# Register reads of the block table moved on TensorE, and one form of the activation transposes for both block widths

### What does this kernel compute?

```python
def moe_ffn(h, router_w, router_b, w_gate, b_gate, w_up, b_up, w_down, b_down):
    ...
    logits = (tok @ router_w + router_b).astype(jnp.float32)
    top_logit, top_e = lax.top_k(logits, TOP_K)
    top_w = jax.nn.softmax(top_logit, axis=-1)
    ...
    def expert_block(args):
        e, idx = args
        xb = tok_pad[idx]
        g = jnp.minimum(xb @ w_gate[e] + b_gate[e], SWIGLU_LIMIT)
        u = jnp.clip(xb @ w_up[e] + b_up[e], -SWIGLU_LIMIT, SWIGLU_LIMIT)
        a = (u + 1.0) * (g * jax.nn.sigmoid(SWIGLU_ALPHA * g))
        return a @ w_down[e] + b_down[e]
    ...
    y = y.reshape(P, D) * slot_w[:, None].astype(y.dtype)
    out = jax.ops.segment_sum(y, slot_tok, num_segments=T + 1)[:T]
    return out.reshape(B, S, D)
```

### Which lines change?

TensorE's three table reads for this block move from ahead of the scatter to behind it. Its three reads for the next block move from behind the down projection, inside a condition, to ahead of it, behind the second part of the gather and outside the condition. The transposes of the activations have one form, all 128 partitions, for both widths, without a branch; the narrow down projection reads them at that form's stride. ScalarE's loop no longer reads the width and no longer branches on it: it always does the wide form of the sigmoid and of the copy. Upper rows that a narrow block doesn't fill are computed on and not read.

```diff
--- before.py
+++ after.py
@@ -571,21 +571,12 @@
                 with sc.If(lap * CHUNKS <= blocks):
                     with sc.Fori(lap, lap + LAP) as b:
                         with sc.If(b * CHUNKS <= blocks):
-                            narrow = sc.value_load(table[0:1, bass.ds(b + TN, 1)], min_val=0, max_val=1)
-                            with sc.If(narrow <= 0):
-                                sc.wait_ge(s["g"], b + 1)
-                                sc.activation(sg, g, ACT.Sigmoid, scale=ALPHA).then_inc(s["sg"], 1)
-                                sc.wait_ge(s["sT"], b + 1)
-                                sc.copy(selT, ps[4][:, 0:S]).then_inc(s["sTs"], 1)
-                                sc.wait_ge(s["aTt"], b + 1)
-                                sc.copy(actT, ps[5][:]).then_inc(s["aTe"], 1)
-                            with sc.If(narrow >= 1):
-                                sc.wait_ge(s["g"], b + 1)
-                                sc.activation(sg[0:SLOTS], g[0:SLOTS], ACT.Sigmoid, scale=ALPHA).then_inc(s["sg"], 1)
-                                sc.wait_ge(s["sT"], b + 1)
-                                sc.copy(selT, ps[4][:, 0:S]).then_inc(s["sTs"], 1)
-                                sc.wait_ge(s["aTt"], b + 1)
-                                sc.copy(actT[:, 0:S], ps[5][:, 0:S]).then_inc(s["aTe"], 1)
+                            sc.wait_ge(s["g"], b + 1)
+                            sc.activation(sg, g, ACT.Sigmoid, scale=ALPHA).then_inc(s["sg"], 1)
+                            sc.wait_ge(s["sT"], b + 1)
+                            sc.copy(selT, ps[4][:, 0:S]).then_inc(s["sTs"], 1)
+                            sc.wait_ge(s["aTt"], b + 1)
+                            sc.copy(actT, ps[5][:]).then_inc(s["aTe"], 1)
                             sc.wait_ge(s["gx"], b + 2)
                             sc.copy(xg, ps[6][:]).then_inc(s["gxs"], 1)
                             sc.wait_ge(s["used"], b * CHUNKS + CHUNKS)
@@ -991,7 +982,7 @@
             def down_narrow(c, w):
 
                 for j in range(4):
-                    at = SLOTS * j + NARROW * (c - 4)
+                    at = P * j + NARROW * (c - 4)
                     for hh in range(2):
                         q = 2 * hh + j % 2
                         m = pe.matmul(ps[7][NARROW * q:NARROW * q + NARROW, :], actT[:, at:at + NARROW],
@@ -1030,13 +1021,12 @@
                 with pe.If(lap * CHUNKS <= blocks):
                     with pe.Fori(lap, lap + LAP) as b:
                         with pe.If(b * CHUNKS <= blocks):
-
+                            with pe.If(b >= 1):
+                                pe.wait_ge(s["ye"], b * CHUNKS)
+                                scatter()
                             loaded = pe.value_load(table[0:1, bass.ds(b + TB, 1)], min_val=0, max_val=16 * NX)
                             turn_ = pe.value_load(table[0:1, bass.ds(b + TR, 1)], min_val=0, max_val=2)
                             narrow = pe.value_load(table[0:1, bass.ds(b + TN, 1)], min_val=0, max_val=1)
-                            with pe.If(b >= 1):
-                                pe.wait_ge(s["ye"], b * CHUNKS)
-                                scatter()
 
                             pe.wait_ge(s["sel"], b + 2)
                             pe.wait_ge(s["g"], b + 1)
@@ -1047,17 +1037,14 @@
                             gather(range(AHEAD))
 
                             pe.wait_ge(s["a"], b + 1)
-                            with pe.If(narrow >= 1):
-                                for j in range(4):
-                                    m = pe.transpose(ps[5][:, SLOTS * j:SLOTS * j + SLOTS], act[0:SLOTS, j:512:4],
-                                                     ident[0:SLOTS, 0:SLOTS])
-                                m.then_inc(s["aTt"], 1)
-                            with pe.If(narrow <= 0):
-                                for j in range(4):
-                                    m = pe.transpose(ps[5][:, P * j:P * j + P], act[:, j:512:4], ident)
-                                m.then_inc(s["aTt"], 1)
+                            for j in range(4):
+                                m = pe.transpose(ps[5][:, P * j:P * j + P], act[:, j:512:4], ident)
+                            m.then_inc(s["aTt"], 1)
 
                             gather(range(AHEAD, KD))
+                            loaded_ = pe.value_load(table[0:1, bass.ds(b + (TB + 1), 1)], min_val=0, max_val=16 * NX)
+                            turn_n = pe.value_load(table[0:1, bass.ds(b + (TR + 1), 1)], min_val=0, max_val=2)
+                            narrow_n = pe.value_load(table[0:1, bass.ds(b + (TN + 1), 1)], min_val=0, max_val=1)
                             pe.wait_ge(s["sTs"], b + 1)
                             pe.wait_ge(s["aTe"], b + 1)
                             with pe.If(narrow >= 1):
@@ -1075,9 +1062,6 @@
                                             down(c, wslot[slot_of(t, c)])
                                 pe.wait_ge(s["gxs"], b + 1)
                             with pe.If(b * CHUNKS + 1 <= blocks):
-                                loaded_ = pe.value_load(table[0:1, bass.ds(b + (TB + 1), 1)], min_val=0, max_val=16 * NX)
-                                turn_n = pe.value_load(table[0:1, bass.ds(b + (TR + 1), 1)], min_val=0, max_val=2)
-                                narrow_n = pe.value_load(table[0:1, bass.ds(b + (TN + 1), 1)], min_val=0, max_val=1)
                                 pe.wait_ge(s["gxs"], b + 2)
                                 pe.wait_ge(s["onehot"], b + 2)
                                 with pe.If(narrow_n >= 1):
```

### What does the profiler show before the change?

The page is one execution under the profiler, slowest core; times in us unless marked ns, Lnnn a source line. Parts: engine busy times, 40 slices in busy tenths (PEclk is TensorE's granted clock), DMA queues, the critical chain, the costliest instruction groups (busy, mean ns, idle before and its releaser), DMA issues.

```text
span 1159.7 us, 19326 instructions
## 1 busy us (share of the span) xinstructions
PE 956.0 (82%) x6682; PEld 425.2 (37%) x6683; DVE 248.8 (21%) x574; ACT 256.5 (22%) x393; POOL 30.7 (3%) x18
## 2 busy tenths in 40 slices
PE   6999999898987789899876666786666668999686
PEld 5667645333333233343332222232222223433232
DVE  2432765112121111211121111110101102111124
ACT  3113313113123111221221111121111111222114
POOL 0060102000000000000000000000000000000000
PEclk9999999999999899999998787898878879999899
DMA  9952235199999999999999999999999999999950
GB/s 329 379 224 74 96 145 218 46 407 429 429 390 428 428 429 428 429 429 374 426 427 431 427 429 429 427 430 427 429 430 427 430 427 428 431 427 428 429 220 37
DMA packets 40603, 420.65 MB, mean 363 GB/s; under 512 B 4935, under 2 KB 6248, under 8 KB 16776
## 3 DMA queue, kind: packets, MB, share of 16 engines
q1 hardware_dynamic: 40584, 420.38, 86.8%
HBM read 419.31 MB, written 1.05 MB: 362 GB/s over the span
## 4 chain that ended last, share of the span: by engine, by line
DMA 48%; PE 46%; issue 3%; DVE 2%; ACT 1%; SPq 0%; DVEq 0%; ACTq 0%
DMA ring<-in_w_up 46%; PE bank L970 8%; PE bank L986 6%; PE bank L655 6%; PE bank L1006 5%; PE bank L952 3%; PE bank L942 3%; PE bank L997 2%; PE bank L1122 2%; PE bank L822 2%; PE bank L645 1%; DMA ring<-in_w_down 1%; PE bank L704 1%; PE bank L794 1%; PE bank L1044 0%
## 5 line engine op out<-in xcount | busy, mean ns | idle before, releaser
L986 PE MATMUL bank<-ring,work 128*32 128x512 f32 x1600 | 231.8, 737 | 110.2 <-DMA ring<-in_w_up 108.7
L970 PE MATMUL bank<-ring,work 128*64 128x512 f32 x704 | 156.1, 595 | 12.5 <-DMA ring<-in_w_up 5.5
L986 PEld LDWEIGHTS bank<-ring,work 128*32 128x32 f32 x1600 | 65.4, 132 | 260.2 <-issue 259.5
L1475 DVE TENSOR_SCALAR work<-bank 64x512 f32<-64x512 f32 x25 | 17.1, 682 | 458.0 <-PE bank L986 458.0
L997 PE MATMUL bank<-ring,work 128*32 128x512 f32 x800 | 91.0, 595 | 3.4 <-issue 3.0
L952 PE MATMUL bank<-work 64*128 64x512 f32 x288 | 72.9, 624 | 23.4 <-issue 23.3
L970 PEld LDWEIGHTS bank<-ring,work 128*64 128x64 f32 x704 | 50.0, 137 | 110.3 <-issue 90.1
L584 ACT ACTIVATE work<-work 64x512 f32<-64x512 f32 x25 | 15.8, 630 | 335.7 <-DVE work L1476 335.7
L1006 PE MATMUL bank<-ring,work 128*64 128x512 f32 x352 | 78.0, 595 | 7.8 <-issue 6.9
L942 PE MATMUL bank<-small,work 128*128 128x64 bf16 x1776 | 73.0, 200 | 0.8 <-DVE small L1368 0.8
L655 PE MATMUL bank<-ring 128*128 128x256 f32 x320 | 72.0, 384 | 0.0
(11 more groups left out here) (269 smaller groups left out, 695.7 us busy)
## 6 DMA issues: line engine op xcount, KB each, us to landing
ring<-in_w_gate SPq DMA_DIRECT2D x62, 2048.0 KB, 28.8
ring<-in_w_up SPq DMA_DIRECT2D x62, 2048.0 KB, 29.2
ring<-in_w_down SPq DMA_DIRECT2D x62, 2048.0 KB, 29.2
ring<-in_w_in SPq DMA_DIRECT2D x6, 2048.0 KB, 15.0
ring<-in_w_out SPq DMA_DIRECT2D x1, 4096.0 KB, 17.2
ring<-in_w_ple_gate SPq DMA_DIRECT2D x2, 2048.0 KB, 30.7
h<-in_x SPq DMA_DIRECT2D x2, 512.0 KB, 4.3
ring<-in_dft SPq DMA_DIRECT2D x4, 256.0 KB, 10.3
```

The costliest lines, as they stand in the source:

```text
L970: m = pe.matmul(ps[bk][64 * hh:64 * hh + 64, :], xg[:, SLOTS * k:SLOTS * k + SLOTS], w[:, j, 512 * hh:512 * hh + 512], start=False, stop=k ...
L986: m = pe.matmul(ps[4][NARROW * q:NARROW * q + NARROW, :], xg[:, SLOTS * k:SLOTS * k + NARROW], (wg, wu)[q // 2][:, j, 512 * (q % 2):512 * ...
```

### How fast was the old version?

| | |
|---|---|
| median of 3 runs | 1162.12 us (1160.13 to 1163.61) |
| time of the profiled execution | 1161.61 us |
| its span | 1159.7 us |
| PE busy | 956.0 us (82%) |
| ACT busy | 256.5 us (22%) |
| DVE busy | 248.8 us (21%) |
| DMA moved | 420.65 MB, mean 363 GB/s |
| PE idle before the narrow gate and up matmuls (L986), for weights | 108.7 us |
| chain that ended last, by engine | DMA 48%; PE 46%; issue 3%; DVE 2%; ACT 1% |

### Did it help?

Run time went up by 1.8%.

The changed kernel takes 1183.09 us (median of 4 runs, 1182.35 to 1183.40) against 1161.87 us: ratio 1.0179, interval 1.0164 to 1.0195. It is 21.2 us slower.

A forecast was written before the change was run, and what follows sets the result against it. Weights and PE were taken to bound the expert loop in turns. Narrow blocks 3.0 us less, wide blocks 1.2 us more, last block 0.6 us more: 1.2 us less in sum, so 1161.0 us, range 1157.5 to 1164.5.

The forecast's parts named there:

- the price of the reads: Expert loop on PE: three register reads estimated at 0.6 us from idle gaps, since no row times a read.
- The rows that the price was read from: Narrow block: 1.60 us idle PE before scatter, 1.08 behind down projection; wide: none behind it, 0.72 ahead.
- two stretches: 224 to 340 and 447 to 577 us: PE holds the chain, about five wide and six narrow blocks.
- the 1.6 us gap ahead of a narrow block's scatter: Idle PE of 1.60 us holding three reads; moving them behind the scatter was to save 0.6 us per narrow block.
- 0.6 us more ahead of the last down projection: Last block, behind the last weights: the 0.32 us gap ahead of its down projection grows 0.6 us by the reads.
- The strongest way to the slower side: Reads nearer 1 us a group, exposed ahead of every down projection: some 11 us, about 1168 us; slower 0.10.

### Why was the prediction wrong?

The prediction said 1161.0 us, no change, and the kernel took 1183.1 us. The main cause is one part of the change: TensorE's three register reads for the next block, moved from behind the down projection to ahead of it. With this move alone the kernel before went from 1161.95 to 1199.46 us; with this move alone taken back the changed kernel took 1156.92 us, 26 us less than with it.

The step that failed first is the price of the reads. The prediction took three of them for 0.6 us, and 0.6 us more ahead of each down projection. They cost at least three times that: the chain of waits of the changed kernel, and then that with only these reads put back, show the gap of the same wide block with three reads and with none:

```profile
247.94 2.82 issue
250.75 8.78 PE bank L997 x32
```

```profile
245.72 0.97 issue
246.69 7.09 PE bank L997 x32
```

The gap grew by 1.85 us for three reads, 0.62 us a read on average ((2.82 - 0.97) / 3), and the average is too low for a read by itself. With one read ahead of the down projection and two behind it, the gap of another wide block was 1.00 us, against 0.67 with none ahead and 2.52 with all three: the first read adds 0.33 us and the other two 0.76 us each. Behind a narrow down projection the gap fell from 1.12 to 0.32 us when one of three reads was taken away from there, 0.80 us. So one read takes some 0.8 us. Why the first adds only 0.33 us ahead of the down projection, no row tells. The Trainium skill, "DMA: Bandwidth & Descriptors", section "Latency and other measured facts", states a floor of about 600 ns for `tensor_load`. If that is what a register read becomes here, which no trace of this case shows, the 0.76 and 0.80 us lie above the floor and agree with it.

The rows that the price was read from were read the wrong way. A wide block showed no idle PE behind its down projection, where three reads stood, and a narrow one showed 1.08 us. Both are what is left of the reads once queued matmuls have covered the rest, so they are lower bounds and no price. The prediction said itself that longer matmuls hide the reads, but then sized them by what shows. The same three reads leave 0 us of idle PE behind a wide down projection of 7.09 us, 1.12 us behind a narrow one of 3.64 us, and add 1.85 us behind the last 0.99 us of the gather. The Trainium skill, "Advanced Engine Details and Errata", section "Engine Queue Depths", gives TensorE a queue of 64 entries. That reads are covered for as long as queued matmuls last fits with it, and the order of these three gaps agrees. Why 1.12 us shows behind 3.64 us of matmuls, which is longer than three reads, no row tells.

A second term was missing from the sum: the clock. Behind many of the new idle gaps the granted clock falls to half, 1.2 GHz, in the down projection. Windows of the changed kernel behind such a gap (stretch: length, busy times of PE, PEld, DVE, ACT and POOL with their counts, then the granted clock as a share of 2.4 GHz, DMA share, GB/s):

```profile
561.45:563.00 1.55, 1.55 (x6) 0.59 (x8) 0.00 (x0) 0.00 (x0) 0.00 (x0) 0.70 1.01 433
563.00:564.50 1.50, 1.50 (x6) 0.42 (x4) 0.00 (x0) 0.00 (x0) 0.00 (x0) 0.50 0.99 426
564.50:567.00 2.50, 2.50 (x12) 0.78 (x10) 0.00 (x0) 0.00 (x0) 0.00 (x0) 0.80 0.29 125
567.00:570.20 3.20, 3.20 (x20) 0.93 (x20) 0.00 (x0) 0.00 (x0) 0.00 (x0) 1.00 0.81 225
```

PE had been idle for 2.52 us; the clock then went to 0.70 and 0.50, and stood at 1.00 again behind 567.00 us. The down projection took 8.78 us for 7.09. By the busy times of all blocks, about 8 of the 11 wide down projections and 12 or 13 of the 25 narrow ones ran so (an estimate: 13.1 and 21.3 us more than before, at 1.7 us each). The Trainium skill, "TensorE: Matmul & The Clock Gate", section "What's actually happening", says that the array's clock passes at half or in full by how busy PE has recently been; the two levels in these windows agree. What this costs was measured by filling the gap: with three throwaway matmuls ahead of the reads, 2.66 us long, the down projection started no earlier, but all of them ran at full speed again, and the kernel took 1175.44 us. So about 8 us of the 26, good to some 3 us, are the least that the clock costs (1183.1 - 1175.4): the filler was longer than most gaps that it filled. The other 18 us (1175.4 - 1156.9) are the most that goes to the time in which the array waits.

That the loss is so much larger in wide blocks than in narrow ones is seen in the chain. From the gather's end to the down projection's end a wide block went from 7.81 us (0.72 + 7.09) to 11.30 us (2.52 + 8.78), 3.5 us more. It gets back only 0.35 us, the idle time ahead of its transposes, as its scatter and its bias matmuls had hardly ever waited. A narrow block gets back nearly all that the reads cost ahead of it, where the clock stays: from the gather's end to the next gate matmul it took 5.82 us (582.17 to 587.99), and 5.77 us with these reads put back (561.08 to 566.85).

A third step was wrong as well: where PE itself, and not a transfer, holds the chain. The prediction counted two stretches, up to 340 and up to 577 us, with five wide and six narrow blocks. The trace of the kernel before has a third, from 979.70 to 1071.37 us, with three wide blocks and a narrow one. The changed kernel lost 5.5 of its 21.5 us there.

What held: that PE holds the chain in the first two stretches, and that the other parts of the change don't cost. The one form of transposes and copies alone took 1160.19 us for 1161.95, and adding the other three reads behind the scatter brings 1156.92: the 1.6 us gap ahead of a narrow block's scatter goes, and a narrow pass falls from 18.73 to 17.37 us in the chain (463.86 to 482.59 us before, 461.44 to 478.81 us with the reads put back); it then waits for VectorE's activation.

That the tail behind the last weights hardly moved, 62.3 us for 62.6, was luck. The prediction had 0.6 us more ahead of the last down projection. In the tail the gap ahead of the last down projection grew from 0.32 to 2.53 us, and that projection took 5.38 us for 3.68. This was made up by the last gate matmuls at a better clock (5.20 us for 6.38) and by the way from ScalarE's last copy to the final gate (5.8 us for 8.7).

The strongest way to the slower side was named, with the right mechanism for the reads: exposed ahead of every down projection, hidden where they had stood. It was given 1 us a group and 1168 us; the group cost nearly 2 us, and the clock and the third stretch weren't in it. Its sum doesn't come out either: 11 us more are about 1173 us, and no row gave the 5 us that it took back from there.

### What carries over to other kernels?

An idle gap that holds register reads shows what is left of them after queued work has covered the rest. To price a move, take the whole read (some 0.8 us here, by taking one read away at a time) and ask what is queued in front of it at the new place: 7 us of matmuls in a down projection hide three reads, 1 us of small gather matmuls doesn't. On TensorE add the clock's fall that can stand behind the new gap: here gaps of 2.0 to 2.9 us had it in about 20 of 36 blocks. And follow the chain to its end before counting the blocks on it; a later stretch can look like the first ones.

One read ahead and two behind took 1156.14 us, none ahead 1156.92 us, three ahead 1183.09 us. The first read is nearly free, and the cost begins behind it; two ahead was not run.

### What did the runs show of the hardware?

- Three register reads from SBUF on TensorE's sequencer add 1.85 us to an idle gap (2.82 - 0.97), the second and third 0.76 us each ((2.52 - 1.00) / 2). They don't delay matmuls that are already queued: with queued filler of 2.66 us, at most 0.34 us of idle PE showed ahead of a wide down projection.
- An idle gap of 2.52 us at a granted clock of 1.00 was followed by 0.70 and then 0.50 in the matmuls behind it. The length of the gap doesn't settle it: one wide down projection behind 2.53 us still took 7.09 us, and one narrow one behind 2.00 us took 5.34 us and another 3.64 us. Behind gaps of 1.00 us wide ones took 7.09 us.
- A float32 matmul of 128x512 with 128x128 weights leaves two rows of 0.43 to 0.44 us in the trace (six matmuls: 12 rows, 5.23 us).
